# Block attention in pairs of heads among the convolution's weight units, and another order of the first transfers

**Trace summary.** One profiled execution on the slowest core, in us unless ns is written; L12 is line 12 of the kernel. 1 busy time (PEld: TensorE's weight loads), 2 busy tenths in 40 slices (PEclk: granted clock), 3 DMA queues, 4 the chain that ended last, 5 costly groups with the idle time before them and its releaser, 6 DMA issues.

```text
span 3075.6 us, 34289 instructions
## 1 busy us (share of the span) xinstructions
PE 2971.6 (97%) x13506; PEld 2327.8 (76%) x13506; DVE 1346.0 (44%) x2254; ACT 1123.0 (37%) x1853; POOL 1131.1 (37%) x533
## 2 busy tenths in 40 slices
PE   6999989899999999999999999999999999999999
PEld 4888867655576788788888777888888667788887
DVE  5333244266553334643333434533335666533323
ACT  3222233255443222333222545422225465422323
POOL 4444434000043344444444222444443333444443
PEclk9999999699999999999999999999999999999999
DMA  6223222100032222232332111233322233222322
GB/s 236 96 96 108 91 93 90 46 31 31 26 104 68 82 96 96 90 96 98 100 107 86 55 55 42 98 99 98 110 96 88 93 99 107 96 96 96 117 89 82
DMA packets 82351, 275.57 MB, mean 90 GB/s; under 512 B 14191, under 2 KB 20591, under 8 KB 81552
## 3 DMA queue, kind: packets, MB, share of 16 engines
q1 hardware_dynamic: 70944, 249.62, 24.6%
q0 software_dynamic: 10816, 22.64, 2.2%
q10 hardware_dynamic: 432, 1.12, 0.1%
HBM read 271.13 MB, written 10.58 MB: 92 GB/s over the span
## 4 chain that ended last, share of the span: by engine, by line
PE 86%; DVE 7%; ACT 4%; issue 2%; DMA 1%; SPq 0%; POOL 0%; ACTq 0%; DVEq 0%; POOLq 0%
PE bank L428 22%; PE bank L430 22%; PE bank L429 22%; PE bank L726 2%; PE bank L730 2%; PE bank L728 2%; PE bank L594 2%; PE bank L576 2%; PE bank L782 1%; PE bank L586 1%; PE bank L702 1%; DVE tmp L1590 1%; PE bank L751 1%; PE bank L921 1%; PE bank L812 1%
## 5 line engine op out<-in xcount | busy, mean ns | idle before, releaser
L2117 POOL TENSOR_TENSOR w_lo<-raw,w_hi 128x1024 fp32r<-128x1024 f32 (+1 forms) x424 | 1079.4, 2546 | 1576.2 <-ACT w_hi L1077 1576.2
L1077 ACT ACTIVATE w_hi<-raw 128x1024 fp32r<-128x1024 f32 (+1 forms) x424 | 469.4, 1107 | 1401.8 <-PE bank L430 1336.7
L428 PE MATMUL bank<-a_hi,w_hi 128*128 128x512 f32 x2144 | 847.0, 395 | 20.9 <-DVE a_lo L1572 14.3
L430 PE MATMUL bank<-a_lo,w_hi 128*128 128x512 f32 x2144 | 836.9, 390 | 0.0
L429 PE MATMUL bank<-a_hi,w_lo 128*128 128x512 f32 x2144 | 836.9, 390 | 0.0
L428 PEld LDWEIGHTS bank<-a_hi,w_hi 128*128 128x128 f32 x2144 | 404.0, 188 | 118.1 <-issue 21.5
L429 PEld LDWEIGHTS bank<-a_hi,w_lo 128*128 128x128 f32 x2144 | 404.3, 189 | 87.6 <-issue 4.8
L430 PEld LDWEIGHTS bank<-a_lo,w_hi 128*128 128x128 f32 x2144 | 404.0, 188 | 84.3
L428 PE MATMUL bank<-h_hi,w_hi 128*128 128x512 f32 x704 | 273.9, 389 | 0.0
L429 PE MATMUL bank<-h_hi,w_lo 128*128 128x512 f32 x704 | 273.9, 389 | 0.0
L430 PE MATMUL bank<-h_lo,w_hi 128*128 128x512 f32 x704 | 273.9, 389 | 0.0
(11 more groups left out here) (303 smaller groups left out, 3621.8 us busy)
## 6 DMA issues: line engine op xcount, KB each, us to landing
raw<-in_w SPq DMA_DIRECT2D x360, 512.0 KB, 3.4
raw<-in_w SPq DMA_DIRECT2D x64, 704.0 KB, 4.1
bias_rows<-bias_table POOLq DMA_DIRECT2D x4, 2048.0 KB, 30.3
strip<-bias_rows POOLq DMA_DIRECT2D x16, 448.0 KB, 3.5
cw<-in_cw POOLq DMA_DIRECT2D x4, 1024.0 KB, 5.6
terms<-forget_cumsum SPq DMA_DIRECT2D x8, 512.0 KB, 7.3
terms<-forget_cumsum SPq DMA_DIRECT2D x8, 384.0 KB, 6.4
x<-in_x_t SPq DMA_DIRECT2D x4, 512.0 KB, 8.1
```

The lines of the kernel that those rows point to most:

```text
L428: mm(dst, high[:, w], hi[:, kbase + b], start=start and b == 0, stop=False)
L430: last = mm(dst, high[:, w], lo[:, kbase + b], start=False, stop=stop and b == nk - 1)
L1077: act(w_hi[v % 3][:, 0:nk * P], raw[v % 5][:, 0:nk * P], ACT.Copy).then_inc(sem("w_hi_ready"), 1)
L2117: eng.tensor_tensor(w_lo[v % 5][:, 0:nk * P], raw[v % 5][:, 0:nk * P], w_hi[v % 3][:, 0:nk * P].bitcast(F32), ALU.subtract).then_inc(sem(" ...
```

**Timings so far.**

| what | value |
|---|---|
| median of 3 runs | 3076.32 us (3074.53 to 3080.82) |
| the profiled execution | 3077.45 us, of which the span is 3075.6 us |
| TensorE busy | 2971.6 us (97%) |
| VectorE, ScalarE, GpSimd busy | 1346.0, 1123.0, 1131.1 us |
| mean granted TensorE clock | 0.985 of full speed |

**Task.**

```python
x = x + 0.5 * swiglu_ffn(rmsnorm(x, ffn1_norm_g), ffn1_w_in, ffn1_w_out)
h = rmsnorm(x, mix_norm_g)
q, kv, nsa_g, conv_in, q_mem, merge_g = jnp.split(h @ w_in, split_points, axis=-1)
q = rmsnorm(q.reshape(b, s, 16, 64), q_norm_g)
kc, vc, ks, vs, kw, vw = ...                       # 4 groups of 64 each
k_cmp = rmsnorm(compress(kc, ...), k_norm_g)       # 31 compressed keys
v_cmp = compress(vc, ...)
# nsa_attention, for each of 16 heads (4 heads share a group's keys and values):
#   o = gate0 * softmax(q k_cmp + bias) v_cmp      compressed branch, 31 keys
#     + gate1 * softmax(q ks + bias) vs            selected branch, causal
#     + gate2 * softmax(q kw + bias) vw            window branch, causal
o_conv = gate_b * (conv3(gate_c * x_in) + conv_b)  # from conv_in, depthwise, width 3
o_mem = memory_attention(q_mem, mem, ...)          # 4 heads, 256 memory rows
x = x + (g_nsa * o_nsa + g_conv * o_conv + g_mem * o_mem) @ w_out   # g = sigmoid(merge_g)
x = x + 0.5 * swiglu_ffn(rmsnorm(x, ffn2_norm_g), ffn2_w_in, ffn2_w_out)
```

**Patch.**

1. **Order of stages.** `STREAM` becomes qkv0, conv, gnsa, qmem, memkv, gmem, wo0, and the weights are packed accordingly.
2. **Block attention in pairs.** One step handles one branch of both heads of a chunk (`h` = 2c + br, 16 steps). The scores of the two heads alternate (rows 0 to 63 and 64 to 127 of the array, different banks), then 20 transposes, then the values of the two heads alternate. The queries are read in place, the bias strips are fetched by SP, and the output goes over the queries.
3. **Compressed branch for both heads at once.** `kcmp` and `vcmp` are laid out block-diagonally with zeros, so one product of 64 columns serves both heads; DVE's and ACT's small passes treat both heads in one instruction each.
4. **Weaving.** In each step TensorE runs two convolution units: 6 matmuls, the scores, 18 matmuls and 14 of the next unit, the transposes, 10 matmuls, the values. DVE's and ACT's parts of the convolution are put between their parts of attention; ACT changes between Exp and Sigmoid each chunk. The convolution's result is written to `mixed`, and gnsa later adds attention to it (two DVE passes a tile for one).
5. **First transfers.** SP issues `hot` and unit 0 before `x`; ACT issues `rel`; ACT makes `a_hi` straight from `x`, and DVE makes `w_lo` of unit 0, `a_lo` and the table's copies. The squares go to ACT and their sum to DVE in a PSUM bank. The table's spreading is cut into four parts between POOL's weight passes of units 12 to 44.
6. **A small shift.** In the forgetting attention POOL masks the terms one weight unit earlier in its queue.

DVE's order in a chunk afterwards: `cmp_bias`, `out` of the previous chunk, `bias` p0, `cmp_low`, `bias` p1, `scale` p0, `scale` p1, `cmp_scale`, `conv_end` of the previous chunk; then for the second branch `bias` p0, `bias` p1, `conv_product`, `scale` p0, `scale` p1, `conv_taps`. `conv_product` waits for the third unit of the chunk, `scale` has a reciprocal, a gate product and four multiplications.

```diff
     ("ffn0_in", 44, K8), ("ffn0_out", 16, K11),
-    ("qkv0", 20, K8), ("qmem", 8, K8), ("memkv", 16, K8), ("gnsa", 8, K8), ("conv", 32, K8),
+    ("qkv0", 20, K8), ("conv", 32, K8), ("gnsa", 8, K8), ("qmem", 8, K8), ("memkv", 16, K8),
...
+            eng.dma_start(hot[:, :], hot_d).then_inc(sem("rel_in"), 16)
+            load(0)
             for c in range(0, NCH, 2):
                 eng.dma_start(x[:, c:c + 2, :], x_t[:, c:c + 2, :]).then_inc(sem(f"x_in{c // 2}"), 16)
...
-            for v in range(NU):
+            conv0 = U0["conv"]
+
+            for v in range(1, NU):
+                if v == U0["qkv0"] + 8:
+                    eng.wait_ge(sem("unit_done"), U0["qkv0"])
+                    eng.wait_ge(sem("rows_stored"), 16 * 4)
+                    head_strips(0)
+                if conv0 + 7 <= v < conv0 + 32 and (v - conv0) % 4 == 3:
+                    c = (v - conv0 - 7) // 4
+                    eng.wait_ge(sem("n_cadded"), c + 1)
+                    eng.wait_ge(sem("n_biased"), 16 * c + 16)
+                    head_strips(c + 1)
...
+                        if f == 0 and i == 0 and k == 0:
+                            eng.wait_ge(sem("const_in"), 16)
...
+            def nsa():
+                u = U0["conv"]
...
+                def conv_unit(n):
+                    if n >= 2:
+                        eng.wait_ge(sem("conv_taken_even" if n % 2 == 0 else "conv_taken_odd"), n // 2)
+                    yield from unit_steps(u + n, bank[6 + n % 2][:, :], a_hi, a_lo)
+
+                def score(c, br, p, i):
+                    r = slice(64 * p, 64 * p + 64)
+                    return mm(tile(p, 3 - i), q_t[r, c, i * P:(i + 1) * P], kk[r, 2 * br + c // 4, 0:(i + 1) * P],
+                              start=True, stop=True, skip_group_check=True)
+
+                def scores(c, br):
+                    h = 2 * c + br
+                    if h:
+                        eng.wait_ge(sem("n_copied"), 5 * h)
+                    score(c, br, 0, 3).then_inc(sem("n_z0"), 1)
+                    score(c, br, 1, 3).then_inc(sem("n_z1"), 1)
+                    score(c, br, 0, 2)
+                    score(c, br, 1, 2)
+                    if br == 0:
+                        eng.wait_ge(sem("n_cadded"), c + 1)
+                    else:
+                        eng.wait_ge(sem("n_ccopied"), c + 1)
+                    score(c, br, 0, 1).then_inc(sem("n_z0"), 1)
+                    score(c, br, 1, 0).then_inc(sem("n_z1"), 1)
+                    eng.wait_ge(sem("n_z0"), 3 * h + 2)
+                    score(c, br, 0, 0).then_inc(sem("n_z0"), 1)
+                    score(c, br, 1, 1).then_inc(sem("n_z1"), 1)
+
...
+                def cmp_scores(c):
+                    if c:
+                        eng.wait_ge(sem("n_copied"), 10 * c)
+                    for i in range(4):
+                        last = mm(bank[4][:, i * 64:(i + 1) * 64], q_t[:, c, i * P:(i + 1) * P],
+                                  kcmp[:, c // 4, :, :].rearrange("p a n -> p (a n)"), start=True, stop=True)
+                    last.then_inc(sem("n_cscored"), 1)
...
+                def cmp_values(c):
+                    eng.wait_ge(sem("n_ccopied"), c + 1)
+                    mm(bank[5][:, :], vcmp[:, c // 4, :], cprob_t[:, :], start=False, stop=False, skip_group_check=True)\
+                        .then_inc(sem("n_cvalued"), 1)
+
+                eng.wait_ge(sem("kcmp_done"), 2)
+                eng.wait_ge(sem("vcmp_done"), 2)
+                cmp_scores(0)
+                for c in range(NCH):
+                    for br in range(2):
+                        first, second = conv_unit(4 * c + 2 * br), conv_unit(4 * c + 2 * br + 1)
+                        advance(first, 6)
+                        scores(c, br)
+                        if br == 1:
+                            cmp_values(c)
+                        advance(first)
+                        advance(second, 14)
+                        turn(c, br, 0)
+                        turn(c, br, 1)
+                        advance(second)
+                        values(c, br)
+                        if br == 0:
+                            cmp_turn(c)
+                        elif c + 1 < NCH:
+                            cmp_scores(c + 1)
...
-            eng.wait_ge(sem("n_out_taken"), 9)
+            tiles_by_four("gnsa", a_hi, a_lo, "tile_taken", taken0["gnsa"])
...
             def ffn(f):
                 if f == 0:
-                    high_parts(f"ffn{f}_norm", a_hi)
+                    eng.wait_ge(sem("vec_in"), 16)
+                    for k in range(NCH):
+                        if k % 2 == 0:
+                            eng.wait_ge(sem(f"x_in{k // 2}"), 16)
+                        act(a_hi[:, k, :], x[:, k, :], ACT.Copy, scale=vcol("ffn0", k)).then_inc(sem("hi_done"), 1)
+                        if k == 3:
+                            split(1)
+                    eng.dma_start(con[:, 2 * P:], con_d[:, 2 * P:]).then_inc(sem("const_rest"), 16)
+                    for k in range(NCH):
+                        if k >= 2:
+                            eng.wait_ge(sem("x0_added"), k - 1)
+                        act(squares[k % 2][:, :], x[:, k, :], ACT.Square).then_inc(sem("x0_squared"), 1)
                     split(2)
+                    eng.wait_ge(sem("eps_set"), 1)
+                    eng.wait_ge(sem("table_stored"), 16)
                 u, q = U0[f"ffn{f}_in"], split_base[f"ffn{f}"]
...
+                def conv_sigmoid(c):
+                    eng.wait_ge(sem("unit_done"), u + 4 * c + 4)
+                    if c:
+                        eng.wait_ge(sem("conv_done"), c)
+                    act(act_t[1][:, :], bank[7][:, :], ACT.Sigmoid).then_inc(sem("conv_taken_odd"), 1)
...
+                for c in range(NCH):
+                    for br in range(2):
+                        h = 2 * c + br
+                        exps(h, 0)
+                        if br == 0:
+                            cmp_exp(c)
+                        exps(h, 1)
+                        ahead("conv", 0, 2 * h, 4)
+                        if br == 0:
+                            conv_gate(c)
+                        copies(h)
+                        ahead("conv", 0, 2 * h + 1, 4)
+                        if br == 0:
+                            conv_factor(c)
+                            cmp_copy(c)
+                        else:
+                            conv_sigmoid(c)
 
             def mem_attention():
                 def exp(t):
...
+                    wait("w_hi_ready", 1)
+                    eng.tensor_tensor(w_lo[0][:, 0:K8 * P], raw[0][:, 0:K8 * P], w_hi[0][:, 0:K8 * P].bitcast(F32),
+                                      ALU.subtract).then_inc(sem("w_lo_ready"), 1)
+                    for k in range(NCH):
+                        wait("hi_done", k + 1)
+                        eng.scalar_tensor_tensor(out=a_lo[:, k, :], in0=x[:, k, :], scalar=vcol("ffn0", k),
+                                                 in1=a_hi[:, k, :].bitcast(F32), op0=ALU.mult, op1=ALU.subtract)\
+                            .then_inc(sem("lo_done"), 1)
...
                     for c in range(NCH):
-                        square(c, c == 0)
+                        wait("x0_squared", c + 1)
+                        if c == 0:
+                            eng.tensor_copy(total, squares[0][:, :]).then_inc(sem("x0_added"), 1)
+                        else:
+                            wait("x0_added", c)
+                            eng.tensor_tensor(total if c < NCH - 1 else sqsum[:, :], total, squares[c % 2][:, :], ALU.add)\
+                                .then_inc(sem("x0_added"), 1)
...
+                def bias(h, p):
+                    c, br = h // 2, h % 2
+                    for n, i in enumerate(f_order):
+                        b, at, w = z_tiles[p][3 - i]
+                        if i == 1:
+                            wait("n_z0", 3 * h + 3)
+                            wait("n_z1", 3 * h + 3)
+                        else:
+                            wait(f"n_z{p}", 3 * h + (1 if i == 3 else 3 if p == 0 else 2))
+                        eng.tensor_tensor_reduce(prob[:, p, p_at[i]:p_at[i] + w], bank[b][:, at:at + w],
+                                                 strip[:, p, (3 - i) * P:S], 1.0, HUGE, ALU.add, ALU.min,
+                                                 stat[:, 4 * p + i:4 * p + i + 1]).then_inc(sem("n_biased"), 1)
...
+                def cmp_low(c):
+                    wait("n_cadded", c + 1)
+                    own(eng.tensor_reduce(low.rearrange("p (i h) -> p i h", h=2), logits, AX.X, ALU.min))
+                    eng.tensor_tensor(logits, logits, each(low), ALU.subtract).then_inc(sem("n_cmin"), 1)
...
+                def conv_product(c):
+                    wait("conv_taken_odd", 2 * c + 1)
+                    wait("unit_done", u + 4 * c + 3)
+                    eng.tensor_tensor(cu[:, 2:S + 2], act_t[0][:, :], bank[6][:, :], ALU.mult)\
```

(32 more changed lines are left out.)

510 lines of the change are left out of this document (195 added, 315 removed).

**Effect.** Faster: a run takes 3.7% less time than it did.

The changed kernel takes 2964.88 us (median of 4 runs, 2964.26 to 2965.64) where the kernel before takes 3077.32: a ratio of 0.9634, 95% interval 0.962 to 0.9649, 112 us faster. Forecast were 2977 us, 12 us too slow, and the range of 2945 to 3010 holds the time. The profiled execution has a span of 2962.9 us, 112.7 less than before.

What follows compares the result with a forecast made beforehand. TensorE, busy 2971.6 of 3075.6 us, was taken as the bound. The woven stage (321 + 28 waits + 2.5 clock = 351) gains 84 and the start 15: 3077.5 − 84 − 15, less 1, gives 2977 us; range 2945 to 3010.

Steps and rivals of the forecast that it cites:

- The bound, and the model: TensorE bounds the kernel; woven stage priced from forgetting attention's iteration: 40.1 us a chunk, 321 for 435 without waits.
- Changes of tiling mode: Switching TensorE between whole-array and half-array matmuls drains it; no separate price, counted within forgetting attention's iteration.
- The waits: Woven stage: POOL passes hold DVE multiplications, so TensorE waits 3.5 us a chunk, 28 in all (bounds 0 and 70).
- The clock: Low TensorE clock at the beginning of the woven stage, after the compression: 2.5 us added.
- What was costed at nothing: Table loads, strips through SP, gnsa's extra pass, moved stages, table spreading, earlier masks in forgetting attention: 0 us.
- The start: Kernel's beginning: earlier first matmul and no wait before the mean, unit 4 at 41.8: gain 15 us (8 to 19).
- the wait of 4 before unit 2: At the start, TensorE waits 4 us for unit 2's weights, since ACT splits that unit only after eight squares.
- A: Woven stage: pairs hide everything, POOL's passes fall beside DVE's chain; 2949 us, chance 0.18.
- B: Woven stage: DVE sets the pace, all four POOL passes a chunk hit its chain, 70 us; 3019 us, chance 0.12.
- D: Weaving holds but the new start gives nothing, taken back by loads and ACT's longer queue; 2992 us, chance 0.08.
- C: Woven stage: short waits bring TensorE's clock to 1.2 GHz, 174 us more for 32 units; 3151 us, chance 0.03.
- My condition for it: The low-clock case decides when 57% of the stage's convolution unit time (99 of 174 us) runs at the low level.

Runs made afterwards that it cites:

- experiment 1: Changed kernel with ACT's split of the next step's second weight tile moved behind the copies of the turned probabilities: 2943.75 us, 0.9552 of the kernel before.
- experiment 4: Changed kernel with all values matmuls of one head issued before those of the other, instead of alternating: 2991.27 us, 0.9705 of the kernel before.
- experiment 10: Changed kernel run once more, unaltered, as a control for small differences: 2964.88 us, 0.9629 of the kernel before.
- experiment 9: Changed kernel with POOL's four passes in forgetting attention back at their old place, one tile later: 2964.72 us, 0.9629 of the kernel before.
- experiment 8: Changed kernel with only the order of the first transfers taken back, new splits and squares kept: 2967.61 us, 0.964 of the kernel before.
- experiment 7: Changed kernel with the old start: old transfer order, old split of the first tiles, old squares on DVE: 2977.86 us, 0.9662 of the kernel before.
- experiment 5: Changed kernel with pairs kept but both convolution units of a step issued ahead of its scores, no weaving: 3118.83 us, 1.0117 of the kernel before.
- experiment 6: Changed kernel with 14 instead of 32 convolution matmuls between scores and transposes: 3036.42 us, 0.9862 of the kernel before.

**Why the prediction was right, point by point.**

**The bound, and the model.** The stage was TensorE's, and a step could be read off forgetting attention's iteration. The sum gave 40.1 us a chunk without waits; experiment 1, which has none, shows 39.44, so 315.6 for 321. Pairs run side by side in scores (2.96) and values (2.37); for the values experiment 4 shows that they do so because they alternate, for the scores this is not shown.

**Changes of tiling mode.** The weaving has four such changes a step and pays for them little: from the last whole-array matmul to the scores it is 0.33 us (611.80 to 612.13), to the values 0.32 (627.11 to 627.43), where two matmuls are 0.23 apart: 0.1 each. Behind scores and values the second whole-array matmul also comes 0.1 late, but so it does behind the transposes (624.96 to 625.27), where the mode doesn't change, so this can't be put down to the change. By the Trainium skill ("TensorEngine Tiling (Array Packing)", Key Properties) such a change drains TensorE; the trace agrees in kind, with 0.1 us each. The prediction was right to count it only through the iteration in its sum.

**The waits: a term mis-sized.** 28 us were predicted; 15.1 are named in the profile and 20.4 vanish without them. The mechanism is as told: multiplications held for the length of POOL's pass, conv_product ahead of them. For the second step I said 1.7 and 0.4, and 1.40 and 0.28 were measured. The first step was wrong: 1.4 for head 1 was said, 0.21 measured. From the start of the scores, S, the multiplications began at S+8.25 and not S+9.1, and POOL's pass at S+8.6 and not S+9.8. So they were through at S+11.7 and not S+12.8, only 0.2 us after TensorE had come for them. In the other direction the sum had no term for the 0.22 us that a wait costs besides its length.

**The clock.** 2.5 us were added for a low clock at the stage's beginning; it was 1.00 there, the term was 0. Together the stage came out 15.5 us too long (321 + 28 + 2.5 for 336.0): 7.6 are waits (28 − 20.4), 2.5 the clock and 5.4 the model's step. The start errs by 1.4 the other way. What the sum did not see is that such waits can bring the clock down even so, once in 40 steps (experiment 10).

**What was costed at nothing** stayed so: TensorE has no wait that names the strips or follows from `gnsa`'s pass or ACT's table loads; nothing from the forgetting attention (experiment 9).

**The start.** 15 predicted, 14.2 at unit 4. It is right in sum and less so in its parts: the wait of 4 before unit 2 was 1.76, but TensorE stood 2.13 in the middle of unit 0, and 1.94 for DVE before unit 4. That ACT would wait for unit 1's load there was foreseen; that POOL's pass would hold DVE's `a_lo` as well was not (experiment 8). The clock has a part that no experiment separates: over 44 to 52 us it was 0.50 before and is 1.00 after. The profile's difference at the stage is 13.6, what experiment 7 gives at the end 9 to 13.

**The rivals.** A (2949, all hidden) did not happen, but it is one line away: experiment 1 is rival A, at 2944. B needed all four passes on the chain; two of four groups of multiplications were held, and the two later passes of a chunk met none. D is refuted by experiment 7. C, the clock, did not happen, and experiments 5 and 6 show that it was a real danger and what kept it off: with the cover of 32 matmuls the waits are 1.4 us at most and the clock is 1.00, but for the one fall in `control`; with 14 it is 0.90; with none 0.78, and the whole gain is lost. My condition for it (57% of the units low) was too narrow, since transposes and values slow down as well.

**Where the gain comes from.** The stage takes 99.2 us less; without the waits for `prob` it would be 119.6 (435.2 − 315.6), so 20.4 are left to POOL's pass. Of the 99.2, 93.6 are less busy time of TensorE (239.5 + 174 for 320.0) and the rest is less standing still. But not all of the 93.6 is less work. These are windows of the kernel before, the whole of block attention and one chunk of it at clock 1.00:

```profile
581.27:842.50 261.23, 239.54 (x1056) 132.17 (x1056) 153.66 (x728) 129.70 (x417) 12.68 (x23) 0.95 0.09 29
657.04:687.84 30.80, 28.50 (x133) 15.86 (x132) 19.16 (x91) 16.09 (x53) 1.69 (x3) 1.00 0.10 31
```

Eight such chunks would be busy for 228.0 us, 11.5 less than the 239.5: that much was the low clock at attention's beginning (0.57), which the changed kernel doesn't have. Some 82 us remain for the pairs and the common compressed branch, which no run parts from each other; nor was the weaving run without the pairs. All of it stands only while the weaving covers the softmax (experiment 5).

**What to carry to other kernels.**

When an iteration elsewhere in the same kernel already has the planned form, its timeline prices the new stage to 2%; what it can't price is who meets whom. Before moving a pass from one engine's idle stretch to a busy one, lay the chain of the late engine and the passes of its neighbour on one time axis, and move the one that nobody waits for: a reordering of one line gave 20 us here. Cover from an independent stream of matmuls should be as long as the softmax: where it was too short here, the time lost was 1.7 to 1.8 times what the waits had grown by (75.2 for 42.4, 156.4 for 91.7), since the clock fell too.

**What the runs showed of the hardware.**

- One DVE multiplication of SBUF by a scalar, 0.27 to 0.49 us by size, can last 2.61 us: about the whole of a GpSimd pass over SBUF (2.38 to 2.60) that it meets. It is one instruction that is held, not four that are slowed. The start shows the same for a pass that reads two SBUF tiles (2.41 for 0.75). A DVE pass with an operand in PSUM that lies inside such a pass takes its usual 0.69.
- A stop of TensorE before the transposes costs 0.22 us more than its length in the profile, 0.16 of it by how the profile counts.
- Values of two heads in the two halves of the array's columns take 2.37 us when their matmuls alternate and 3.93 when one head follows the other.
- Behind waits of 4.20 us, or of 2.43 us shortly after one of 1.61, transposes run at 1.2 GHz (ten in 2.4 us for 1.25). Behind waits of 1.40 and 0.28 with dense work between them the clock stayed at 2.4 GHz in 39 of 40 steps and fell in one: short waits make a fall rare here, not impossible.
- The start's clock differs between executions of one program (0.89 and 1.00 over 28 to 44 us), and unit 4 with it (44.20 and 43.00). Differences of 2 us at the start can't be told from that.
